# Merge-gate weights split into high and low halves by ScalarE and GpSimd, and the gates' products made of three single-pass terms

## The chip, the cores and the metric

The kernel runs on all 8 cores of one Trainium2 chip, each core with its own 128 rows of the output and no exchange between cores. The metric is the device time of the slowest core in microseconds (us). A core has TensorE (PE in the profile, with PEld for the loads of the stationary operand), VectorE (DVE), ScalarE (ACT), GpSimd (POOL), and SyncE (SP), which issues nearly all transfers in one fixed order.

## The reference

One decoder layer on 1024 rows of 1024 features, float32 throughout. Three mixers (convolution, sparse attention, gated recurrence) read the same normalized rows `h`; each result is weighted by a sigmoid gate which is itself a projection of `h`:

```python
h = rms_norm(x, norm_mix) * (1.0 + sc1) + sh1
u = h @ w_in                       # inputs of the three mixers
gm_conv, gm_nsa, gm_lru = split(sigmoid(h @ w_merge + b_merge), 3)
merged = gm_conv * y_conv + gm_nsa * y_nsa + gm_lru * y_lru
x = x + g1 * (merged @ w_out)
h2 = rms_norm(x, norm_ffn) * (1.0 + sc2) + sh2
a, b = split(h2 @ w_ffn_in, 2)
x = x + g2 * ((silu(a) * b) @ w_ffn_out)
```

The change touches `h @ w_merge`: a product of 128 own rows x 1024 with 1024 x 3072.

## The kernel before

**Work and stages.** A core computes keys, values and the recurrence for up to 1024 positions, but the merge gates, the attention's queries, the merge and the feed-forward only for its own 128 rows. In order of time: normalization and transposes of `x`; projections over all positions with the recurrence beside them; `conv_in`; then, for own rows, the projections `lg` and `q` (eight weight units, `whole_two`); then the attention, eight heads as steps `u` = 0 to 7; then the merge, `w_out`, and the feed-forward in 11 blocks.

**Units and rings.** Weights arrive as units of 512 KB (128 partitions x 1024 float32), in the order of the list `UNITS`, into a ring of nine buffers `RAWU` (four more, `RAWX`, from the feed-forward on). SyncE's `load_unit` waits until TensorE has used the unit that lay in that buffer before: the first gate unit takes the buffer of `a3`, the next four those of `lg0` to `lg3`, then those of `q0` to `q3`, and the gate unit with index n (from 9 on) that of the gate unit n - 9. SyncE's program is in order, so a wait there holds back all later transfers.

**Two ways to multiply float32.** `whole_two` (line 1066) multiplies float32 by float32: the profile shows two matmul records for each product of 128x128 by 128x512. The other way, used by the feed-forward (`by_two`, line 1049) and the projections over all positions, splits both operands: ScalarE writes a rounded copy of the unit (`make_hi`, line 343, type float32r, into a ring `HIU`), VectorE writes the remainder over the raw unit (`make_low`, line 349, into `LOU`, the same bytes as `RAWU`), and TensorE adds three products, high x high, low x high and high x low, in one pass each.

**The attention stage, around the change.** The gates' products are used as filling work for TensorE: `FILL` gives each of the steps 0 to 5 one half of one branch's gates, four units of two products, in four parts spread over the step (`fill`). Parts 0 and 1 of step 0 run ahead of `scores(0)`. The sum gathers in PSUM bank 7; VectorE's `used` (line 1679) adds the bias and frees the bank with `fill_used`, for which part 0 of the next step waits. Around it, in each step, TensorE makes the scores of the next head (line 1106), turns the probabilities (line 1115) and multiplies them with the values (line 1127). VectorE does `maxima(u + 1)` (lines 1628, 1630), for u < 4 twelve taps of the convolution (line 1520), `weights`, two to five rows of the modulation (`mod_row`, line 1329), `used` and `outputs` (lines 1648 to 1650). ScalarE does the exponentials (line 756) and the copies of turned probabilities (line 765). Each `mod_row` reads a 512 KB row from three buffers `MP`; SyncE issues a row (line 459) only when VectorE has finished the row three before it, and the unit loads behind it in SyncE's program wait as well.

**The entrance of the stage.** TensorE makes `lg` (four units), then `q0` and `q1`, then transposes `LGTOK` (line 1080), which ScalarE's `put(LGTOK...)` (line 634) has copied out of PSUM, then `q2`, `q3`, a small product (line 1084), the transposes of `q`, two parts of the first gate, and `scores(0)`. VectorE meanwhile runs the taps of the first pair of channel groups and `KL` (line 1601).

GpSimd only builds tables in the first 9 us and has nothing to do after that.

Of the kernel before, what the change touches and what calls it, by code (L numbers as in the profile page):

```python
# [18 lines left out]
F32 = mybir.dt.float32  # L19
# [5 lines left out]
P = 128  # L25
# [68 lines left out]
WHOLE = ("w1", "mod", "lg", "q", "gate_", "out_", "wo") + CONV_UNITS  # L94
# [8 lines left out]
def slots(units, n, extra, extra_first, lent=()):  # L103

    slot, before, count, last = {}, {}, {}, {}
    ring = list(range(n))
    for u in units:
        if lent and u == AT["ks"]:
            ring = [i for i in ring if i not in lent]
        if u == AT["fi00"]:  # L110
            more = list(range(n, n + extra))
            ring = list(lent) + ring
            ring = more + ring if extra_first else ring + more
        i = ring.pop(0)
        ring.append(i)
        slot[u] = i
        if i in last:
            before[u] = last[i]
        count[u] = count.get(last.get(i), 0) + 1
        last[i] = u  # L120
    return slot, before, count
# [10 lines left out]
def build(nc):  # L132
# [17 lines left out]
    with ctx:  # L150
# [51 lines left out]
        OWN_ROWS = OWNH[:, :, HALO:NCV]  # L202
        BM = at("BM", [P, D], F32, 58.5)
# [57 lines left out]
        def sm(a, n):  # L261
# [22 lines left out]
            ln_rec ln_rstd ln_norm ln_tanh ln_silu y_full att_hi att_lo merged_step mp_used g1_mm g1_ready g2_mm g2_ready  # L284
# [60 lines left out]
        def make_low(dve, name):  # L345
# [4 lines left out]
                              ALU.subtract).then_inc(s["w_lo"], 1)  # L350

        def wait_unit(pe, name):

            pe.wait_ge(s["w_lo"], SPLIT.index(AT[name]) + 1)
# [194 lines left out]


        @block.scalar
        def _(act):
# [179 lines left out]
            act.wait_ge(s["lru_done"], CC)  # L732
            act.activation(KH[:], KALL[:], ACT.Copy).then_inc(s["att_hi"], 1)
            put(LGTOK[:], 0, HW, unit_used("lg3"), "lg_out")
# [43 lines left out]
            MERGE_GATE_AT = (2, 4, 7)  # L778
            exps(0)
            for u in range(NST):  # L780

                turned_p(u, 0)
                turned_p(u, 1)
                if u == 5:
# [6 lines left out]
                turned_p(u, 2)  # L791
                turned_p(u, 3)
                if u < NST - 1:
                    exps(u + 1)
                if u - 1 in OI:
                    turned_o(u - 1)
# [68 lines left out]
        def _(pe):  # L865
# [275 lines left out]
            def fill(job, part):  # L1141
# [7 lines left out]
                if kind == "gate":  # L1149
                    whole_two(PS[:, 7, :], f"gate_{job[1]}{job[2]}", OWN_ROWS, part, KT)  # L1150
                    return
# [144 lines left out]
        def _(dve):  # L1296
# [311 lines left out]

            taps(0, 22, 24)
# [289 lines left out]
```

## Time and profile before

| | |
|---|---|
| median of the runs | 508.89 us (2 runs, 505.61 to 512.18) |
| the profiled execution, own time | 494.67 us |
| its span on the slowest core (core 2) | 492.9 us (the cores: 475.1 to 492.9) |
| busy on core 2 | PE 88%, PEld 67%, DVE 71%, ACT 45%, POOL 1% |
| mean DMA rate on core 2 | 220 GB/s, 108.65 MB in all |
| matmuls of line 1066 on `OWNH` (`lg`, `q` and the gates) | 128 records, 62.6 us |

The profiled execution is one run, 14.2 us below the median; its shares and durations are used, and the sum is then set on the median. "Busy" counts an engine's instructions; a chain of waits follows the work that ended last back from the end. The steps of the attention stage can be told by the twelve score matmuls of line 1106 at the start of each.

### The profile page before, as it was taken

To read this page: it belongs to the slowest core of one execution; us is meant where nothing else is said; L and a number is where in the kernel's file an instruction comes from. 1 tells how busy PE (TensorE), PEld (TensorE's weight loads), DVE (VectorE), ACT (ScalarE), POOL (GpSimd) and SP (SyncE) were. 2 spreads that over 40 slices of the span, in tenths; PEclk is the share of its full clock that TensorE was granted. 3 is DMA by queue.
4 is the path that set the end of the run, shared out by engine and by line. 5 is a ranking of instruction groups with operands and counts; after the bars stand their busy time and mean duration, and the time that the engine had idled before them with its cause. 6 is when DMAs were issued, how large, how long until landed. Compare 5 with 4: busy or idle time off the path is not lost.

```text
span 492.9 us, 5498 instructions; the slowest of 8 cores (475.1 to 492.9 us)
## 1 busy us (share of the span) xinstructions
PE 436.2 (88%) x1931; PEld 328.2 (67%) x1931; DVE 348.0 (71%) x647; ACT 220.3 (45%) x332; POOL 6.5 (1%) x24
## 2 busy tenths in 40 slices
PE   0556999999998299999999989999996999999994
PEld 0435888877796188566766666766444888888873
DVE  3779996565499806999987748575244797887755
ACT  2357342202463537333334241262246776765751
POOL 5000000000000000000000000000000000000000
PEclk9979999999999789998999995999997888888887
DMA  8999641417413906997679896868697999999911
GB/s 180 342 324 315 172 156 44 127 44 170 129 47 116 218 25 205 320 336 257 198 225 311 241 295 198 283 174 274 197 295 261 272 325 334 313 334 324 327 66 43
DMA packets 34571, 108.65 MB, mean 220 GB/s; under 512 B 7536, under 2 KB 8432, under 8 KB 34544
## 3 DMA queue, kind: packets, MB, share of 16 engines
q1 hardware_dynamic: 30384, 107.28, 69.8%
q10 hardware_dynamic: 4160, 1.03, 1.5%
q8 instruction: 15, 0.25, 0.2%
q14 instruction: 12, 0.10, 0.1%
HBM read 106.74 MB, written 0.52 MB: 218 GB/s over the span
## 4 chain that ended last, share of the span: by engine, by line
PE 83%; DMA 7%; DVE 5%; ACT 2%; issue 2%; SPq 0%; DVEq 0%; ACTq 0%
PE PS L1066 19%; PE PS L1049 14%; PE PS L935 10%; PE PS L892 9%; PE PS L1281 6%; PE PS L1127 5%; PE PS L1106 4%; PE PS L993 4%; DMA X<-x 3%; PE PS L1115 3%; PE PS L958 3%; DMA ST<-ST 2%; DMA WM<-mod 2%; PE PS L970 1%; PE PS L1175 1%
## 5 line engine op out<-in xcount | busy, mean ns | idle before, releaser
L1066 PE MATMUL PS<-RAWU,OWNH 128*128 128x512 f32 x128 | 62.6, 622 | 0.0
L765 ACT ACTIVATE PT<-PS 128x512 f32<-128x512 f32 (+1 forms) x32 | 16.6, 542 | 71.2 <-PE PS L1115 71.2
L349 DVE TENSOR_TENSOR LOU<-RAWU,HIU 128x1024 fp32r<-128x1024 f32 x37 | 44.0, 1221 | 3.1 <-ACT HIU L343 3.0
L1329 DVE CUSTOM_DVE_ANT_0 MP<-MP,CROW,COLS 128x1024 f32<-128x1024 f32 x24 | 30.4, 1281 | 12.6 <-DMA MP<-mod_rest 12.3
L343 ACT ACTIVATE HIU<-RAWU 128x1024 fp32r<-128x1024 f32 x37 | 37.3, 1051 | 3.1 <-DMA RAWU<-units 3.1
L1066 PEld LDWEIGHTS PS<-RAWU,OWNH 128*128 128x128 f32 x128 | 23.4, 199 | 20.2 <-issue 19.8
L884 PE MATMUL PS<-IDENT,X 128*128 128x128 f32 x64 | 12.6, 369 | 24.1 <-DVE X L1316 24.1
L1127 PEld LDWEIGHTS PS<-V,PT 128*128 128x128 f32 x208 | 26.5, 192 | 8.9 <-issue 7.8
L1520 DVE SCALAR_TENSOR_TENSOR CACC<-CVI,COLS,CACC 128x128 f32<-128x128 f32 x120 | 32.3, 346 | 0.0
L892 PE MATMUL PS<-HH,HIU 128*128 128x512 f32 x64 | 26.4, 413 | 3.9 <-DVE HL L1361 3.8
L884 PEld LDWEIGHTS PS<-IDENT,X 128*128 128x128 f32 x64 | 10.7, 193 | 25.7 <-issue 15.5
L1127 PE MATMUL PS<-V,PT 128*128 128x64 f32 x208 | 26.2, 269 | 0.6 <-ACT PT L765 0.6
L892 PE MATMUL PS<-HL,HIU 128*128 128x512 f32 x64 | 25.9, 404 | 0.0
L892 PE MATMUL PS<-HH,LOU 128*128 128x512 f32 x64 | 25.8, 404 | 0.0
L1049 PE MATMUL PS<-LOU,H2H 128*128 128x512 f32 x56 | 24.1, 431 | 0.0
L349 DVE TENSOR_TENSOR LOX<-RAWX,HIU 128x1024 fp32r<-128x1024 f32 x15 | 18.0, 1222 | 8.6 <-ACT HIU L343 8.6
L1049 PE MATMUL PS<-HIU,H2H 128*128 128x512 f32 x52 | 23.0, 443 | 1.0 <-issue 1.0
L935 PE MATMUL PS<-HH,HIU 128*128 128x512 f32 (+1 forms) x96 | 22.9, 381 | 0.0
L1329 DVE CUSTOM_DVE_ANT_0 WM<-WM,CROW,COLS 128x1024 f32<-128x1024 f32 x16 | 20.2, 1280 | 3.7 <-DMA WM<-mod 3.7
L1049 PE MATMUL PS<-HIU,H2L 128*128 128x512 f32 x52 | 22.8, 438 | 0.0
L349 DVE TENSOR_TENSOR LOU<-RAWU,HIX 128x1024 fp32r<-128x1024 f32 x18 | 21.2, 1221 | 1.6 <-ACT HIX L343 1.6
L935 PE MATMUL PS<-HH,LOU 128*128 128x512 f32 (+1 forms) x96 | 21.2, 363 | 0.0
(255 smaller groups left out, 949.2 us busy)
## 6 DMA issues: line engine op xcount, KB each, us to landing
RAWU<-units SPq DMA_DIRECT2D x119, 512.0 KB, 7.1
MP<-mod_rest SPq DMA_DIRECT2D x24, 512.0 KB, 7.8
RAWX<-units SPq DMA_DIRECT2D x21, 512.0 KB, 6.8
WM<-mod SPq DMA_DIRECT2D x16, 512.0 KB, 11.6
X<-x SPq DMA_DIRECT2D x8, 512.0 KB, 12.6
RAWU<-mod_rest SPq DMA_DIRECT2D x8, 512.0 KB, 6.3
BM<-b_merge SPq DMA_DIRECT2D x3, 512.0 KB, 7.0
ST<-ST ACTq DMA_DIRECT2D x4, 252.0 KB, 8.8
```

The costliest lines, as they stand in the source:

```text
L343: act.activation(high_half(name), raw(name), ACT.Copy).then_inc(s["w_hi"], 1)
L349: dve.tensor_tensor(low_half(name), raw(name), high_half(name).bitcast(F32), ALU.subtract).then_inc(s["w_lo"], 1)
L884: last = pe.transpose(out, X[:, i, k * P:(k + 1) * P], IDENT[:])
L892: ins = pe.matmul(PS[:, c + 4 * half, :], w[:, k % 2, c * P:(c + 1) * P], h[:, k, positions(half)], start=(k == 0 and n == 0), stop=(k == ...
L935: last = pe.matmul(out, w[:, k, :], h[:, k, a:a + n], start=(i == 0), stop=(i == 3 * KT - 1))
L993: last = pe.matmul(PS[:, bank + h, 0:NCV], w[:, k, :], OWNH[:, k, :], start=(k == 0), stop=(k == KT - 1))
L1049: last = pe.matmul(out, h[:, k, :], w[:, i, cols], start=(n == 0), stop=(n == len(terms) - 1))
L1066: last = pe.matmul(out, h[:, k, :], w[:, i, :], start=(k == 0), stop=(k == nk - 1))
L1127: last = pe.matmul(PS[:, 6, br * HD:(br + 1) * HD], PT[0:m, (NG * u + k) % 2, n - 4 * k, :], v, start=(n == 0 or TILES[n - 1][0] != br), s ...
L1281: last = pe.matmul(PS[:, 6 + h, :], y[:, i % 2, f, :], w[:, 0, h * HW:(h + 1) * HW], start=(i == 0 and f == 0 and n == 0), stop=(i == NF - ...
L1329: return dve.tensor_tensor_reduce(w, w, CROW[:], 1.0, bias, ALU.mult, ALU.add, out)
L1520: ins = dve.scalar_tensor_tensor(CACC[:, c, :], src, w, CACC[:, c, :], ALU.mult, ALU.add)
```

## The change

The gate units leave the list `WHOLE` and so get a high and a low half. ScalarE makes the high halves of all 24 gate units (`hi` at given places of its program: two ahead of `put(LGTOK...)`, one ahead of `exps(0)`, one behind it, and four in each of the steps 0 to 4). GpSimd makes all 24 low halves with the same `make_low`, counted by a semaphore of its own. The own rows are split once, `OWH` by ScalarE and `OWL` by VectorE, into a region that is free by then. Four buffers of the ring `HIU` serve the gates, and the feed-forward's order of buffers changes accordingly. TensorE's `fill` calls `by_two` instead of `whole_two`: six matmuls in place of two float32 products for each unit. Loads and their order are the same.

```diff
-WHOLE = ("w1", "mod", "lg", "q", "gate_", "out_", "wo") + CONV_UNITS
+WHOLE = ("w1", "mod", "lg", "q", "out_", "wo") + CONV_UNITS
@@ slots
+        if lent and u == AT["gate_lru00"]:
+            ring = [0, 1, 2, 3]
         if u == AT["fi00"]:
-            ring = list(lent) + ring
+            ring = [4, 5, 0, 1, 2, 3] if lent else ring
@@ build
+        OWH = at("OWH", [P, KT, P], F32R, 128)
+        OWL = at("OWL", [P, KT, P], F32R, 132)
@@ make_low
             dve.tensor_tensor(low_half(name), raw(name), high_half(name).bitcast(F32),
-                              ALU.subtract).then_inc(s["w_lo"], 1)
+                              ALU.subtract).then_inc(s["gw_lo" if name.startswith("gate_") else "w_lo"], 1)
@@ wait_unit
-            pe.wait_ge(s["w_lo"], SPLIT.index(AT[name]) + 1)
+            n = SPLIT.index(AT[name]) + 1
+            if name.startswith("gate_"):
+                pe.wait_ge(s["gw_lo"], n - SPLIT.index(AT["gate_lru00"]))
+            elif AT[name] > AT["gate_lru00"]:
+                pe.wait_ge(s["w_lo"], n - 24)
+            else:
+                pe.wait_ge(s["w_lo"], n)
@@ gpsimd, behind the tables
+            for name in UNITS[AT["gate_lru00"]:AT["out_lru00"]]:
+                make_low(pool, name)
@@ scalar
             act.wait_ge(s["lru_done"], CC)
+            act.activation(OWH[:], OWN_ROWS, ACT.Copy).then_inc(s["own_hi"], 1)
             act.activation(KH[:], KALL[:], ACT.Copy).then_inc(s["att_hi"], 1)
+            gate_units = UNITS[AT["gate_lru00"]:AT["gate_lru00"] + 24]
+            hi(gate_units[0])
+            hi(gate_units[1])
             put(LGTOK[:], 0, HW, unit_used("lg3"), "lg_out")
...
+            hi(gate_units[2])
             exps(0)
+            hi(gate_units[3])
             for u in range(NST):
+                ahead = gate_units[4 * u + 4:4 * u + 8]
                 turned_p(u, 0)
                 turned_p(u, 1)
+                for name in ahead[0:1]:
+                    hi(name)
...
                 turned_p(u, 2)
+                for name in ahead[1:2]:
+                    hi(name)
                 turned_p(u, 3)
                 if u < NST - 1:
                     exps(u + 1)
+                for name in ahead[2:4]:
+                    hi(name)
@@ tensor, fill
                 if kind == "gate":
-                    whole_two(PS[:, 7, :], f"gate_{job[1]}{job[2]}", OWN_ROWS, part, KT)
+                    if job == FILL[0][0] and part == 0:
+                        pe.wait_ge(s["own_lo"], 1)
+                    by_two(PS[:, 7, :], f"gate_{job[1]}{job[2]}", OWH, OWL, part)
                     return
@@ vector, behind KL
+            def own_low():
+                dve.wait_ge(s["own_hi"], 1)
+                dve.tensor_tensor(OWL[:], OWN_ROWS, OWH[:].bitcast(F32), ALU.subtract).then_inc(s["own_lo"], 1)
+
+            own_low()
             taps(0, 22, 24)
```

## Rows read from the trace of the kernel before

**Rows 1.** The page, chain of waits: shares of the span by engine.
```profile
PE 83%; DMA 7%; DVE 5%; ACT 2%; issue 2%; SPq 0%; DVEq 0%; ACTq 0%
```
**Rows 2.** Core 2, two stretches of 10 us, steps 1 to 5: busy by engine.
```profile
core 2: us, PE busy (x) PEld busy (x) DVE busy (x) ACT busy (x) POOL busy (x), PEclk, DMA share, GB/s
100.00:110.00 10.00, 10.00 (x45) 8.26 (x44) 6.66 (x11) 0.86 (x1) 0.00 (x0) 1.00 0.09 35
...
230.00:240.00 10.00, 10.00 (x56) 7.49 (x55) 9.79 (x30) 3.25 (x8) 0.00 (x0) 0.94 0.31 109
...
235.76:249.98 14.22, 14.22 (x73) 9.78 (x73) 12.36 (x35) 5.66 (x16) 0.00 (x0) 1.00 0.67 216
249.98:264.50 14.52, 14.52 (x76) 9.90 (x72) 11.39 (x33) 4.33 (x10) 0.00 (x0) 1.00 0.94 276
264.50:278.87 14.37, 14.37 (x74) 9.93 (x74) 10.87 (x32) 5.56 (x12) 0.00 (x0) 1.00 0.93 275
278.87:296.60 17.73, 15.41 (x82) 10.75 (x80) 9.82 (x23) 5.56 (x12) 0.00 (x0) 0.98 0.97 273
296.60:316.62 20.02, 20.02 (x81) 13.83 (x81) 12.12 (x27) 4.87 (x11) 0.00 (x0) 0.76 0.81 239
```
**Rows 3.** Chain of waits, core 2: start, length, what; several stretches.
```profile
99.70 10.93 PE PS L935 x48
...
209.97 0.44 PE PS L1080 x4
210.41 3.44 PE PS L1066 x8
...
294.28 2.32 issue
296.60 4.71 PE PS L1106 x12
```
**Rows 4.** Split instructions of line 343 and line 349, page part 5.
```profile
L349 DVE TENSOR_TENSOR LOU<-RAWU,HIU 128x1024 fp32r<-128x1024 f32 x37 | 44.0, 1221 | 3.1 <-ACT HIU L343 3.0
L343 ACT ACTIVATE HIU<-RAWU 128x1024 fp32r<-128x1024 f32 x37 | 37.3, 1051 | 3.1 <-DMA RAWU<-units 3.1
```
**Rows 5.** Loads of the second and the thirteenth gate unit, time to landing.
```profile
L445 SPq DMA_DIRECT2D RAWU<-units x1: 328/328/328, 201.4 to 201.4; - x1
DMA to landing us min/median/max: 11.4/11.4/11.4
...
L445 SPq DMA_DIRECT2D RAWU<-units x1: 431/431/431, 237.0 to 237.0; - x1
DMA to landing us min/median/max: 4.5/4.5/4.5
```
**Rows 6.** ScalarE in order of time: start, length, idle before.
```profile
206.58 0.60 ACT L634 ACTIVATE LGTOK<-PS 128x512 f32<-128x512 f32 x1 [0.41 <-PE PS L1066]
```
**Rows 7.** GpSimd in order of time: the one selection over 1024 columns.
```profile
4.62 1.04 POOL L545 TENSOR_SCALAR_AFFINE_SELECT BS<-BS 128x1024 f32<-128x1024 f32 x1
```
**Rows 8.** VectorE in order of time, before and beside that selection.
```profile
4.54 0.17 DVE L1304 TENSOR_SCALAR COLS<-COLS 128x8 f32<-128x8 f32 x1
4.74 0.94 DVE L1307 TENSOR_SCALAR COLS<-COLS 128x4 f32<-128x4 f32 x1
```
**Rows 9.** VectorE's two costliest groups in step 3 (264.50 to 278.87).
```profile
L1329 DVE CUSTOM_DVE_ANT_0 MP<-MP,CROW,COLS 128x1024 f32<-128x1024 f32 x3 | 3.8, 1279 | 0.0
L1520 DVE SCALAR_TENSOR_TENSOR CACC<-CVI,COLS,CACC 128x128 f32<-128x128 f32 x12 | 3.2, 351 | 0.0
```
**Rows 10.** VectorE in order of time at the entrance and in steps 0, 4.
```profile
217.64 3.76 DVE L1520 SCALAR_TENSOR_TENSOR CACC<-CVI,COLS,CACC 128x128 f32<-128x128 f32 x14
222.38 1.23 DVE L1628 CUSTOM_DVE_ANT_0 PB<-PS,BS 128x1024 f32<-128x1024 f32 x1 [0.89 <-PE PS L1107]
...
236.54 0.68 DVE L1679 TENSOR_TENSOR GM<-PS,BM 128x512 f32<-128x512 f32 x1
...
293.95 1.28 DVE L1329 CUSTOM_DVE_ANT_0 MP<-MP,CROW,COLS 128x1024 f32<-128x1024 f32 x1 [4.34 <-DMA MP<-mod_rest]
```

More of the change, by code:

```diff
@@ L283, in build @@
             att_mx att_ex att_tg att_ev att_pg att_oo att_step small_mm small_used g_diag fill_used gm_ready ln_sq
-            ln_rec ln_rstd ln_norm ln_tanh ln_silu y_full att_hi att_lo merged_step mp_used g1_mm g1_ready g2_mm g2_ready
+            ln_rec ln_rstd own_hi own_lo gw_lo ln_norm ln_tanh ln_silu y_full att_hi att_lo merged_step mp_used g1_mm g1_ready g2_mm g2_ready
             mt_mm m_out x1_ready x1_sq x1_recip x1_rstd xn_ready x2t_mm h2_plain h2_hi h2_lo
```

## The prediction

> **What bounds the kernel now.** I read the page's chain of waits first: TensorE holds 83% of it [rows 1], so a cheaper product can pay, if nothing else comes last. Then the attention stage, where the gates are, cut into stretches at the score matmuls [rows 2]. In steps 1 to 3 TensorE is busy in every microsecond of steps of 14.22, 14.52 and 14.37 us (mean 14.4), at full clock. But VectorE is close behind: 12.36, 11.39 and 10.87 us (mean 11.5). ScalarE is busy for 4.3 to 5.7 us of each, GpSimd for nothing. Step 4 takes 17.73 us, because a row of the modulation came late: VectorE waited 4.34 us for it [rows 10], TensorE then stood 2.32 us, and the next twelve score matmuls took 4.71 us [rows 3] (the granted clock of step 5 is 0.76; it had fallen towards its lower level of 1.2 GHz after the stand). So step 5 takes 20.02 us.
>
> Then the entrance of the stage, in order of time for ScalarE and VectorE. ScalarE's `LGTOK` copy starts at 206.58 and takes 0.60 us [rows 6]; TensorE transposes it at 209.97 [rows 3], 2.8 us after its end. VectorE's taps end at 221.40, and it stands only 0.89 us before `maxima(0)` at 222.38 [rows 10]. From there to the first `used`, done at 237.22 [rows 10], it hardly stands (9.79 of the 10 us from 230 [rows 2]): step 0 belongs to VectorE.
>
> **TensorE's products.** Two units are eight records of line 1066, 3.44 us [rows 3], so 1.72 us each. The new way is six single-pass matmuls. The nearest row is the projection's 48 matmuls in 10.93 us, 0.228 each [rows 3], so 1.37 us a unit: 0.35 us less. Over 24 units that is 8.4 us. The first four units lie ahead of or in step 0, which VectorE paces; there I count nothing. Steps 1 to 5 could each be 1.4 us shorter. Nothing is gained if the granted clock of these steps fell to about 0.8, but in the projections the same kind of matmul had full clock with TensorE always busy (100 to 110 us [rows 2]), so I keep 1.37.
>
> **ScalarE.** 24 high halves at 1.05 us [rows 4] and `OWH`, of the same size, at the same price. In a step that is 4.2 us beside 5.7 at most, in a step of over 13 [rows 2]; the copies of turned probabilities that come behind a high half are needed only after another gate part. Cost nothing, as long as the unit has landed. In the steps it has: the first unit for step 3 was issued at 237.0 and landed 4.5 us later [rows 5], and its high half comes in step 2, from 249.98 on [rows 2]. At the entrance it has not.
>
> **The new wait at the entrance.** The two high halves stand ahead of the `LGTOK` copy in ScalarE's program. The second gate unit takes the buffer of `lg0`, is issued at 201.4 and lands 11.4 us later, at 212.8 [rows 5]. High half 1.05, copy 0.60: `LGTOK` is ready at 214.45, not at 207.18. TensorE, done with `q1`, stands from 209.97 to about 214.5: 4.5 us, and behind it in its queue are `q2`, `q3`, the turning of `q` and the scores, for which VectorE and ScalarE wait. After a stand of 2.32 us the scores ran at half rate [rows 3]; here the two `q` units (3.44 us) could take up to 3.4 us more. `OWH` ahead of `KH` (1.05), and `own_low` on VectorE, 1.22 us by the other remainders [rows 4], are covered by the same stand.
>
> **GpSimd's low halves: price.** No row shows a two-input operation there. A one-input selection over 1024 columns took 1.04 us [rows 7]. That is the lower end. Twice that, 2.1 us, if the two inputs are read one after the other, is my value; for comparison VectorE's takes 1.22. Four in a step are 8.4 us, which GpSimd alone could do in any step. The Trainium skill, "GPSIMD Engine Reference", section "Performance versus the Vector engine", gives 4,497 ns for such an addition over 2048 columns; half of it is an estimate of 2.25 us, and the sum would then be about 2 us higher. No run here shows it yet.
>
> **GpSimd's low halves: what they block.** A VectorE instruction on 128x8 took 0.17 us just before GpSimd's selection began; the next, on 128x4, took 0.94 and ended with it, at 5.68 against 5.66 [rows 7, 8]. So the two engines exclude each other for whole instructions, at least for this kind. For VectorE's two-input kinds, which are the taps and the modulation rows, no row tells; bounds are no blocking and full blocking. I take full blocking, as the nearest row is a full one. The skill's page "SBUF — State Buffer", section "Who interferes with whom", says that a VectorE instruction with two inputs in SBUF contends with a GpSimd instruction that reads SBUF, and that the later one waits for the whole of the other. That speaks against this change; by it the sum stays as it is here, and without any such rule it would be near the first rival's.
>
> In steps 1 to 3 the excluding work is three rows, 3.8 us, and twelve taps, 3.2 us [rows 9], plus 8.4 of GpSimd: 15.4 us if everything else of VectorE (11.5 - 7.0 = 4.5 us) lies beside a low half, 19.9 us if none does. Before, the step was 14.4. The last two low halves of a step fall on the maxima, which do not exclude, so I go near the lower end: 16.2, or +1.8 a step, +5.4 us for three; ends -4.2 (no blocking: TensorE's 1.4 a step) and +16. It reaches TensorE because a late `used` holds bank 7 and late maxima hold the exponentials. SyncE's row loads slip along, as each waits for a row finished three before.
>
> At the entrance three low halves (units 0 to 2) fall among the taps: with `own_low` 1.2 + 6.3 = 7.5 us more on VectorE against a stand of 0.89 and what TensorE loses there. I take +7 for the entrance; ends 3.8 (the wait of 4.5 less VectorE's bit of slack, clock unhurt) and 8.6 (all blocked, clock low). In step 0, three more before `used` (units 3 to 5), one and a half of them beside taps: +3, ends 0 and 5.
>
> Steps 4 and 5 have no taps. Step 4 keeps four low halves (8.4) and five rows (6.4), 14.8 us, beside 17.73 now. They shorten by 1.4 each, -2.8. If the late row also came in time, it would be 3.3 (17.73 - 14.4) and about 4.5 less; I keep that as an end, since VectorE is later too.
>
> **Sum.** 7 + 3 + 5.4 - 2.8 = +12.6 us, rounded to +12. On the profiled execution's own time, 494.67, that is 507. The median of the runs shown is 14.2 above that execution; on it, 508.89 + 12 = 521 us.
>
> **Rivals.** (a) VectorE's two-input work does not wait for GpSimd. Then the entrance costs about 6 (the wait and some slow clock), steps 1 to 5 give 7.0 back: -1, 508 us. For it: no row shows the exclusion for these kinds. Against: the stretched instruction [rows 8]. The case that the products do not get cheaper, with the clock near 0.8, gives 515 and is counted here. (b) Exclusion is real but the low halves are short (1.04) or lie in VectorE's gaps of 2 to 3 us a step: entrance 6, step 0 1.5, steps 1 to 3 unchanged, the last two -2.8: +5, 514 us. (c) The other side: VectorE never blocks and the late row's stall at 294.28 goes. All 24 units pay, -8.4, steps 4 and 5 lose 3.3 and 4.5 more, the entrance costs its 4.5: -11.7, 497 us. It decides if the rows of step 4 land before VectorE wants them, now that the loads before them are freed earlier. Against it: the DMA engines' share in steps 2 to 4 is 0.93 to 0.97 [rows 2], so rows hardly come sooner, and the landing at 212.8 is no matter of luck.
>
> **How the numbers follow.** Forecast 0.49, (a) 0.27, (b) 0.18, (c) 0.06. A measurement of this kernel can tell about 2%, 10.2 us, from no change. Faster by over 2%: 0.06, (c) alone. Slower by over 2%: the forecast, 0.49 (what part of it falls short is made up by the worse ends of (b)). Within: 0.45. The forecast's own range is 514 to 534. The whole range takes in (a) and (b) down to 504 and the forecast's ends to 530.
>
> **What would show it.** The entrance: `LGTOK` copied at about 213.9 with ScalarE idle on a transfer of units before the first high halves, TensorE idle near 210. The products: 1.4 us a unit. The blocking: taps and rows on VectorE longer than 0.35 and 1.28 us where GpSimd is busy, steps 1 to 3 of 16 us with TensorE idle before gate parts or turned probabilities. Low halves of 2.1 us by the distance between starts. I am wrong if taps keep their length beside GpSimd's instructions (then (a)), if steps 1 to 3 are near 13 us, or if the two high halves found their units landed.

## The result, and the profile of the changed kernel

The changed kernel takes 521.17 us (median of eleven runs, 518.26 to 534.9). On the same chip the kernel before took 499.43 us (median of ten runs, 488.67 to 512.18). The ratio of comparable runs is 1.061 (95% interval 1.057 to 1.066): **6.1% slower**, about 30 us. The comparison leaves out executions slowed on one die by a lower granted clock, and both runs behind the 508.89 us and the profiled execution of the kernel before are of that kind. Against the rest, the kernel before takes about 491 us (521.17 / 1.0613). That the time came out at the predicted 521 is luck: the change costs 30 us and not 12, and the base was lower by about as much.

The profile page of the changed kernel (core 0): busy time by engine, and the shares of the chain of waits that ended last.

```profile
PE 431.6 (83%) x1979; PEld 337.0 (65%) x1979; DVE 387.6 (75%) x648; ACT 246.6 (48%) x357; POOL 71.7 (14%) x48
...
PE 65%; DVE 15%; DMA 13%; issue 4%; ACT 3%; SPq 0%; DVEq 0%; ACTq 0%
...
L353 POOL TENSOR_TENSOR LOU<-RAWU,HIU 128x1024 fp32r<-128x1024 f32 x24 | 65.2, 2734 | 253.2 <-ACT HIU L347 253.2
L347 ACT ACTIVATE HIU<-RAWU 128x1024 fp32r<-128x1024 f32 x61 | 62.9, 1053 | 16.6 <-DMA RAWU<-units 16.3
```

Before, TensorE held 83% of the chain, VectorE 5% and transfers 7% [rows 1]. Now VectorE holds 15% and transfers 13%. GpSimd, which did nothing in this stage, has 24 instructions with a mean span of 2.73 us (line 353). ScalarE's high halves cost what they cost before (1.05 us, [rows 4]).

**Where the time went.** The starts of the scores divide the stage. This table has the means over all eight cores, in us, worked out from the starts of the `LGTOK` transposes, of `scores(0)`, `scores(2)`, `scores(5)` and `scores(7)`, of the feed-forward's first matmul, and from the spans. The kernels of the experiments, which the next section explains, are in it too. `e8_late_triple` stands beside the kernel before, as it does the same until step 2. The rows are from several chips, and the last two from one on which the kernel before takes 496.4 us (487.7 to 491 on the others), so those two are best compared with each other.

```
kernel                start to LGTOK  to scores(0)  to scores(2)  steps 1-3  steps 4,5  to feed-forward  to the end    sum
before                         208.8           9.6          14.8       43.9       34.7             61.8       111.9  485.5
e8_late_triple                 207.8           9.6          15.2       43.6       35.0             60.5       109.5  481.2
after                          216.5          11.0          21.0       53.1       39.0             60.5       110.9  512.0
e1_entrance                    209.9           8.9          25.2       51.6       42.2             60.5       111.1  509.3
e2_small_low                   214.9          11.2          16.0       39.2       35.1             60.3       109.4  486.1
e3_both                        208.7           8.9          20.6       40.3       34.2             60.3       109.6  482.7
e5_dummy                       209.1          17.8          18.9       49.7       39.1             60.4       109.9  505.0
e10_before_no_rows             211.9          10.1          14.5       43.6       31.2             61.5       112.7  485.5
e11_both_no_rows               212.2           8.5          19.6       39.6       28.5             62.4       113.4  484.1
```

Against the kernel before, the changed one loses 7.7 us ahead of the `LGTOK` transposes, 1.4 up to `scores(0)`, 6.2 up to `scores(2)`, 9.2 in steps 1 to 3 and 4.3 in steps 4 and 5: 28.8 us, all between the entrance and step 5. Step 4 alone has 4.0 of the last 4.3 (16.9 to 20.9 us).

The chain of waits of the changed kernel, core 0 (start, length, what), has both mechanisms. Behind it stand the two GpSimd instructions that run beside its middle part (start, length, what, idle before):

```profile
199.79 1.73 PE PS L1092 x4
201.54 14.97 DMA RAWU<-units
216.53 1.06 ACT HIU L347
217.59 0.49 ACT LGTOK L647
...
218.12 1.11 PE PS L1106 x4
219.23 5.98 PE PS L1092 x8
...
245.16 7.39 DVE CACC L1548 x12
...
252.67 2.11 DVE SM L1671
...
254.80 2.27 DVE SM L1672
...
301.87 1.38 PE PS L1075 x6
...
321.14 5.21 issue
326.36 4.71 PE PS L1132 x12
```

```profile
252.32 4.72 POOL L353 TENSOR_TENSOR LOU<-RAWU,HIU 128x1024 fp32r<-128x1024 f32 x2 [0.98 <-ACT HIU L347]
```

Read it from the top. A matmul frees a buffer at 201.5, the second gate unit takes 14.97 us to land in it, ScalarE makes its high half, and only then copies `LGTOK`, which was ready long before. TensorE's transposes start at 218.12, where they started at 209.97 before (core 2, [rows 3]). Then eight records of `q` take 5.98 us, where they took 3.44: TensorE had stood 8 us, and the granted clock in the 10 us from 210 is 0.70 (in the kernel before it was 1.00 there on the same core). The middle part is VectorE's: twelve taps in 7.39 us, where 0.346 each would be 4.2, and then two instructions on three and one elements of each partition, 2.11 and 2.27 us. Each of them waited for a low half: the two low halves take 4.72 us together and end at 257.04, and the two small instructions take 4.4 and end at 257.07. A unit's six matmuls take 1.38 us. The stand before `scores(6)` is still there, 5.21 us on this core.

### The profile page after: what moved, and what is told of

Read it like the earlier page. It is cut to its first block, busy times and chain, and to the rows that moved or that the text cites. A ratio compares the mean times of both kernels' runs of the same rounds, so it can differ in the third digit from the quotient of the medians.

```text
span 517.5 us, 5668 instructions; the slowest of 8 cores (503.9 to 517.5 us)
## 1 busy us (share of the span) xinstructions
PE 431.6 (83%) x1979; PEld 337.0 (65%) x1979; DVE 387.6 (75%) x648; ACT 246.6 (48%) x357; POOL 71.7 (14%) x48
## 3 DMA queue, kind: packets, MB, share of 16 engines
q10 hardware_dynamic: 4160, 1.03, 1.7%
## 4 chain that ended last, share of the span: by engine, by line
PE 65%; DVE 15%; DMA 13%; issue 4%; ACT 3%; SPq 0%; DVEq 0%; ACTq 0%
PE PS L1075 14%; PE PS L961 10%; PE PS L918 9%; PE PS L1092 8%; DMA RAWU<-units 6%; PE PS L1309 5%; DVE CACC L1548 5%; PE PS L1019 3%; PE PS L1153 3%; PE PS L984 3%; PE PS L1132 3%; DMA X<-x 3%; DMA ST<-ST 2%; PE PS L1141 2%; DVE PB L1661 2%
## 5 line engine op out<-in xcount | busy, mean ns | idle before, releaser
L353 POOL TENSOR_TENSOR LOU<-RAWU,HIU 128x1024 fp32r<-128x1024 f32 x24 | 65.2, 2734 | 253.2 <-ACT HIU L347 253.2
L347 ACT ACTIVATE HIU<-RAWU 128x1024 fp32r<-128x1024 f32 x61 | 62.9, 1053 | 16.6 <-DMA RAWU<-units 16.3
L1548 DVE SCALAR_TENSOR_TENSOR CACC<-CVI,COLS,CACC 128x128 f32<-128x128 f32 x120 | 47.2, 468 | 0.0
L1357 DVE CUSTOM_DVE_ANT_0 MP<-MP,CROW,COLS 128x1024 f32<-128x1024 f32 x24 | 35.1, 1484 | 5.0 <-DMA MP<-mod_rest 4.7
L1075 PE MATMUL PS<-HIU,OWH 128*128 128x512 f32 x48 | 24.0, 500 | 12.7 <-DVE GM L1712 12.7
L353 DVE TENSOR_TENSOR LOX<-RAWX,HIU 128x1024 fp32r<-128x1024 f32 x15 | 18.2, 1223 | 8.8 <-ACT HIU L347 8.8
L1075 PE MATMUL PS<-HIU,H2H 128*128 128x512 f32 x52 | 21.6, 415 | 1.0 <-issue 1.0
L1505 DVE TENSOR_TENSOR RI<-RI,RA 128x1024 f32<-128x1024 f32 x4 | 4.9, 1224 | 22.9 <-ACT RA L678 22.9
L1075 PE MATMUL PS<-LOU,H2H 128*128 128x512 f32 x56 | 21.8, 390 | 0.0
L1075 PE MATMUL PS<-HIU,H2L 128*128 128x512 f32 x52 | 21.4, 411 | 0.0
## 6 DMA issues: line engine op xcount, KB each, us to landing
WM<-mod SPq DMA_DIRECT2D x16, 512.0 KB, 11.4
```

The source lines that it names most:

```text
L347: act.activation(high_half(name), raw(name), ACT.Copy).then_inc(s["w_hi"], 1)
L353: dve.tensor_tensor(low_half(name), raw(name), high_half(name).bitcast(F32), ALU.subtract).then_inc(s["gw_lo" if name.startswith("gate_") ...
L1075: last = pe.matmul(out, h[:, k, :], w[:, i, cols], start=(n == 0), stop=(n == len(terms) - 1))
L1357: return dve.tensor_tensor_reduce(w, w, CROW[:], 1.0, bias, ALU.mult, ALU.add, out)
L1548: ins = dve.scalar_tensor_tensor(CACC[:, c, :], src, w, CACC[:, c, :], ALU.mult, ALU.add)
```

## The experiments

Five of these kernels leave something out and so do not compute the layer: `e2_small_low`, `e3_both` and `e4_write_only` lack most of the low halves, and `e10_before_no_rows` and `e11_both_no_rows` lack most modulation rows. They serve to time a part. Each ratio is to the kernel before on the same chip.

**The two parts alone.** `e1_entrance` keeps the low halves on GpSimd and takes the wait out of the entrance: the first two high halves move behind the copies of the queries, and `scores(0)` runs ahead of the first two gate parts.

```diff
-            hi(gate_units[0])
-            hi(gate_units[1])
             put(LGTOK[:], 0, HW, unit_used("lg3"), "lg_out")
...
                 act.activation(QH[:, js], QS[:, js], ACT.Copy).then_inc(s["att_hi"], 1)
+            hi(gate_units[0])
+            hi(gate_units[1])
...
-            fill(FILL[0][0], 0)
-            fill(FILL[0][0], 1)
             pe.wait_ge(s["qs_ready"], GROUP)
...
             scores(0)
+            fill(FILL[0][0], 0)
+            fill(FILL[0][0], 1)
```

> The changed kernel with the first two high halves moved behind ScalarE's copies of the queries, and scores(0) put ahead of the first two gate parts on TensorE; everything else as changed. Theory A (the wait for landing units costs the entrance, and GpSimd's low halves exclude VectorE for whole instructions): LGTOK is copied at about 206.6 again and maxima(0), which moved by 12.6 us, comes 7 to 9 us earlier; the ratio to the kernel before falls from 1.061 to about 1.045. Theory B (the entrance is late because VectorE is late there, whatever ScalarE waits for): maxima(0) stays within 2 us of where it is and the ratio at 1.06.

Measured: 1.048 (1.045 to 1.051). The entrance as the change has it is worth 1.3% of 6.1%. `LGTOK` is copied at 207.0 us in the mean, where it was at 215.7, and `scores(0)` starts 8.7 us earlier. But `maxima(0)` comes only 4.2 us earlier, not 7 to 9 as expected, and 4.2 us more are lost up to `scores(2)`.

`e2_small_low` keeps the entrance and shortens GpSimd's instructions to 8 of 1024 columns; the third product of a unit uses the high half in place of the low one, so that the number of matmuls stays.

```diff
+            n = 8 if name.startswith("gate_") else UW
-            dve.tensor_tensor(low_half(name), raw(name), high_half(name).bitcast(F32),
+            dve.tensor_tensor(low_half(name)[:, 0:n], raw(name)[:, 0:n], high_half(name).bitcast(F32)[:, 0:n],
...
+                pair = lambda w: (w[0], w[0]) if name.startswith("gate_") else w
-                parts = [(halves(f"{name}{i}", 2), (2 * i, 2 * i + 1), every) for i in QK]
+                parts = [(pair(halves(f"{name}{i}", 2)), (2 * i, 2 * i + 1), every) for i in QK]
```

> The changed kernel with GpSimd's low halves made for 8 of 1024 columns only, and the third product of the gates using the high half in place of the low one: the same number of instructions, waits and matmuls, but no long GpSimd instruction. Theory A: steps 0 to 3 lose their excess; taps are back at 0.27 us each and the 128x3 operations at 0.2, steps 1 to 3 near 13 us; some 17 to 20 us of the 30 go, ratio 1.02 to 1.03, what is left is the entrance. Rival C (the time goes to the chain load, high half, low half, product, that is to waiting and to ScalarE's 24 extra instructions): no more than 5 us go, ratio 1.05.

Measured: 1.009 (1.006 to 1.012). So 5.2 of the 6.1% are GpSimd's long instructions, more than expected (1.02 to 1.03 was to be left). In the table they cost 1.4 us up to `scores(0)` (both columns), 5.0 up to `scores(2)`, 13.9 in steps 1 to 3 and 3.9 in steps 4 and 5. First VectorE's groups from 200 to 360 us (core 0) in the changed kernel, then the same in this one: line, operation, tiles and count, busy time, mean ns of one, idle before.

```profile
L1548 DVE SCALAR_TENSOR_TENSOR CACC<-CVI,COLS,CACC 128x128 f32<-128x128 f32 x116 | 46.2, 472 | 0.0
L1357 DVE CUSTOM_DVE_ANT_0 MP<-MP,CROW,COLS 128x1024 f32<-128x1024 f32 x23 | 33.8, 1493 | 5.0 <-DMA MP<-mod_rest 4.7
L1671 DVE TENSOR_TENSOR SM<-SM,GT 128x3 f32<-128x3 f32 x7 | 11.1, 1586 | 0.2
L1661 DVE CUSTOM_DVE_ANT_0 PB<-PS,BS 128x1024 f32<-128x1024 f32 x8 | 9.8, 1220 | 1.4 <-PE PS L1133 1.4
L1672 DVE TENSOR_TENSOR SM<-SM 128x1 f32<-128x1 f32 x7 | 9.6, 1374 | 0.2
```

```profile
L1359 DVE CUSTOM_DVE_ANT_0 MP<-MP,CROW,COLS 128x1024 f32<-128x1024 f32 x24 | 30.3, 1280 | 10.8 <-DMA MP<-mod_rest 10.5
L1550 DVE SCALAR_TENSOR_TENSOR CACC<-CVI,COLS,CACC 128x128 f32<-128x128 f32 x112 | 30.2, 346 | 0.0
L1663 DVE CUSTOM_DVE_ANT_0 PB<-PS,BS 128x1024 f32<-128x1024 f32 x8 | 9.8, 1223 | 2.2 <-PE PS L1135 2.2
...
L1673 DVE TENSOR_TENSOR SM<-SM,GT 128x3 f32<-128x3 f32 x8 | 1.3, 163 | 0.3
L1674 DVE TENSOR_TENSOR SM<-SM 128x1 f32<-128x1 f32 x8 | 1.3, 159 | 0.3
```

A tap goes from 472 back to 346 ns, a modulation row from 1493 to 1280, the two small operations from 1586 and 1374 to 163 and 159. The maxima, which take one operand from PSUM and one from SBUF, are 1220 and 1223: they never waited, though 24 of the 64 on all cores began beside a low half. What stretches here is the work with two operands in SBUF, whatever its size. On this core that is 15 us of taps, 5 of rows and 18.5 of small operations (11.1 - 7 x 0.163, 9.6 - 7 x 0.159), 38 us of VectorE's time.

Core 0 is not typical in how the waiting is shared. The same groups from 200 to 360 us on core 3 of the changed kernel:

```profile
L1548 DVE SCALAR_TENSOR_TENSOR CACC<-CVI,COLS,CACC 128x128 f32<-128x128 f32 x112 | 49.3, 515 | 0.0
L1357 DVE CUSTOM_DVE_ANT_0 MP<-MP,CROW,COLS 128x1024 f32<-128x1024 f32 x23 | 49.2, 2164 | 3.2 <-DMA MP<-mod_rest 3.0
...
L1671 DVE TENSOR_TENSOR SM<-SM,GT 128x3 f32<-128x3 f32 x8 | 3.3, 410 | 0.3
```

There the rows have 20 us of waiting, the taps 19 and the small operations 4. Worked out in the same way for every core (200 to 360 us, each instruction's length less the median of its kind in `e2_small_low`), the small operations have 4 to 18.5 us (8.7 in the mean), the rows 12.3 and the taps 15.6, and the sum is 30 to 44 us, 36.6 in the mean. So the cores agree better on the sum than on which instruction waits.

`e3_both` is both edits together. It asks whether the cheaper products then pay.

> Both edits together: entrance as before the change, low halves of 8 columns with the high half in the third product. Theory A: what is left is TensorE's gain, 0.35 us a unit, and perhaps the late row's stall: ratio 0.975 to 0.99. Rival C: 1.03 or more, since ScalarE's instructions and the chain of waits are all still there.

Measured: 1.002 (0.999 to 1.005). **A miss:** nothing is left to gain. The products do pay: steps 1 to 3 take 40.3 us, where the kernel before takes 43.9. The gain is spent elsewhere; the chain of waits, core 4, shows where:

```profile
219.59 4.71 PE PS L1134 x12
...
224.72 6.61 PE PS L1076 x18
231.33 2.57 PE PS L1134 x12
...
295.31 2.73 issue
298.04 4.71 PE PS L1134 x12
```

`scores(0)` takes 4.71 us at the low clock, `scores(1)` 2.57 at the high one, and the three units between them 6.61 instead of 4.14 (18 x 0.23). In the kernel before, two gate parts lay ahead of `scores(0)`, where TensorE waits for the chain of `q` anyway; ahead of the scores their place saved 0.7 us (9.6 to 8.9), behind them they cost 5.8 (14.8 to 20.6). A stand before `scores(6)` is there as before, 2.73 us on this core.

**Exclusion, or low halves that come late?** `e5_dummy` is the kernel before with 24 GpSimd instructions, each released when TensorE has used the gate unit four before; ScalarE waits for the last of them only behind the stage.

```diff
+            pool.wait_ge(s["lru_done"], CC)
+            for n in range(24):
+                pool.wait_ge(*unit_used(UNITS[AT["gate_lru00"] + n - 4]))
+                pool.tensor_tensor(SCR[:], CROW[:], CROW[:], ALU.subtract).then_inc(s["scr"], 1)
+                pool.wait_ge(s["scr"], n + 1)
```

> The kernel before the change, with nothing of the change in it, and 24 GpSimd instructions of 128x1024 with two inputs added (a constant row minus itself into a scratch tile nobody reads), each released when TensorE has used the gate unit four before. Theory A (exclusion of VectorE's two-input work by GpSimd's, for whole instructions): some 0.9 us of VectorE's time for each, as in the changed kernel; taps stretch where they run; 15 to 25 us in all, ratio 1.03 to 1.05. Rival C (the extra time comes from the chain of high and low halves): 1.00 to 1.005, as nothing waits for these instructions.

Measured: 1.049 (1.040 to 1.057). The exclusion alone, with no product, no high half and no wait of the entrance changed, costs 4.9%. That `e2_small_low` gave back about as much (5.2%) is in part chance, as the time is lost elsewhere: 8.2 us ahead of `scores(0)`, where the first of these instructions meet the taps, and 5.8 in steps 1 to 3. VectorE, core 1, in order of time, and then GpSimd (start, length, what, idle before):

```profile
211.54 12.57 DVE L1528 SCALAR_TENSOR_TENSOR CACC<-CVI,COLS,CACC 128x128 f32<-128x128 f32 x22
...
246.08 1.58 DVE L1638 TENSOR_SCALAR SM<-SM 128x3 f32<-128x3 f32 x1
```

```profile
211.43 7.81 POOL L554 TENSOR_TENSOR SCR<-CROW 128x1024 f32<-128x1024 f32 x4 [202.64 <-PE PS L1074]
220.90 8.73 POOL L554 TENSOR_TENSOR SCR<-CROW 128x1024 f32<-128x1024 f32 x2 [1.66 <-PE PS L1074]
...
245.75 1.89 POOL L554 TENSOR_TENSOR SCR<-CROW 128x1024 f32<-128x1024 f32 x1 [3.98 <-PE PS L1074]
```

The same 22 taps take 5.86 us on the same core of the kernel before. Here four GpSimd instructions of together 7.81 us run among them. The waiting is mutual: two GpSimd instructions from 220.90 on span 8.73 us, while one that meets little takes 1.89. Work on one tensor can wait too: the 128x3 operation at 246.08, with one tensor and no second, began beside the GpSimd instruction of 245.75 and ended with it. It takes 0.70 us in the mean of the 64 on all cores, where it takes 0.17 in `e2_small_low`.

**Reading or writing?** `e4_write_only` is `e2_small_low` with two memory fills of 128x1024 ahead of each shortened low half.

```diff
             for n, name in enumerate(UNITS[AT["gate_lru00"]:AT["out_lru00"]]):
+                pool.wait_ge(s["w_hi"], SPLIT.index(AT[name]) + 1)
+                for m in range(2):
+                    pool.memset(SCR[:], 0.0).then_inc(s["scr"], 1)
+                    pool.wait_ge(s["scr"], 2 * n + m + 1)
                 make_low(pool, name)
```

> The small low halves, but ahead of each of them GpSimd fills a scratch tile of 128x1024 twice with zeros (it writes and reads nothing), with the same third product as before it; entrance as in the changed kernel. If GpSimd excludes VectorE's two-input instructions only where it reads SBUF (Theory A as the page on SBUF has it), the taps keep 0.27 us and the ratio lies within 0.01 of that of the small low halves alone, plus what two fills of some 1 us add to the wait of the first gate parts. If any long GpSimd instruction excludes VectorE, taps and 128x3 operations stretch by the fills' length, and the ratio is near 1.05.

Measured: 1.012 (1.009 to 1.014), within 0.3% of `e2_small_low`, though GpSimd is busy for 45.7 us more. Its groups on GpSimd and on VectorE, core 0:

```profile
L565 POOL MEMSET SCR<- 128x1024 f32 x48 | 45.7, 953 | 237.2 <-ACT HIU L348 235.8
...
L1555 DVE SCALAR_TENSOR_TENSOR CACC<-CVI,COLS,CACC 128x128 f32<-128x128 f32 x114 | 30.8, 344 | 0.0
L1670 DVE TENSOR_SCALAR SM<-SM 128x3 f32<-128x3 f32 x8 | 2.3, 290 | 0.3
...
L1678 DVE TENSOR_TENSOR SM<-SM,GT 128x3 f32<-128x3 f32 x8 | 1.3, 162 | 0.3
```

The taps and the small two-operand work keep their length. One kind doesn't: the 128x3 operation on one tensor takes 290 ns (170 in `e2_small_low`). The Trainium skill, "SBUF — State Buffer", section "Who interferes with whom", says that a VectorE instruction with two inputs in SBUF contends with a GpSimd instruction that reads, and not with one that only writes, and that whichever comes second waits for the whole of the first. The 344 and 162 ns here, and the 1586 ns of the changed kernel, agree.

**VectorE makes the low halves itself.** `e6_dve_low` is the changed kernel with GpSimd idle.

```diff
-            for name in UNITS[AT["gate_lru00"]:AT["out_lru00"]]:
-                make_low(pool, name)
...
             own_low()
+            low(gu[0])
+            low(gu[1])
...
                     maxima(u + 1)
+                for name in (gu[3:4] if u == 0 else gu[4 * u + 2:4 * u + 4]):
+                    low(name)
...
+                for name in gu[4 * u + 4:4 * u + 6]:
+                    low(name)
                 weights(u)
```

(`low(gu[2])` stands behind `maxima(0)`, ahead of the next taps.)

> The changed kernel with all 24 low halves made by VectorE, at the points of its program where their high halves are due; GpSimd idle, entrance as changed. 24 times 1.22 us are 29 us of VectorE's own time, in place of 24 GpSimd instructions of 2.7. Theory A: VectorE paces step 0 (two to four more low halves, +4) and steps 1 to 3 become 11.5 + 4.9 = 16.4 us, 2 more than before, with 11 from the entrance: ratio near 1.035 to 1.045, better than with GpSimd, because a low half costs VectorE 1.2 us instead of up to 2.7 of standing. If GpSimd's low halves were mostly hidden, this is slower than the changed kernel (over 1.06).

Measured: 1.049 (1.042 to 1.056), a little above what was expected. VectorE's taps are back at 344 ns, its rows at 1281, and its 24 low halves take 28.4 us (1218 ns each): 28 us of its own work cost less than the same work given to an engine that had nothing to do.

**Can the small operations be kept clear?** `e12_weights_first` is `e1_entrance` with `weights(u)` right behind the maxima, ahead of the taps.

```diff
                     maxima(u + 1)
+                weights(u)
...
-                weights(u)
                 rows_first = len(MOD_STEP[u]) - ROWS_LATE[u]
```

> The changed kernel with the entrance as before (ratio 1.048), and in each step VectorE's three small operations of `weights` moved ahead of the twelve taps. In the changed kernel the two of them with two inputs take 1.59 and 1.37 us on average in place of 0.16, as they stand where GpSimd waits for the end of the taps. If it is only the place: they fall to 0.2 to 0.5 us and 1 to 3 us a step come back in steps 0 to 3, ratio 1.025 to 1.04. If each low half excludes VectorE for its whole length wherever it falls, the wait moves to the taps and rows, and the ratio stays within 1.043 to 1.053.

Measured: 1.049 (1.044 to 1.053), against 1.048 for `e1_entrance`. VectorE's groups, core 0, 200 to 360 us:

```profile
L1548 DVE SCALAR_TENSOR_TENSOR CACC<-CVI,COLS,CACC 128x128 f32<-128x128 f32 x112 | 45.1, 476 | 0.1
L1357 DVE CUSTOM_DVE_ANT_0 MP<-MP,CROW,COLS 128x1024 f32<-128x1024 f32 x24 | 41.1, 1730 | 4.9 <-DMA MP<-mod_rest 4.9
...
L1671 DVE TENSOR_TENSOR SM<-SM,GT 128x3 f32<-128x3 f32 x8 | 3.4, 421 | 0.3
L1672 DVE TENSOR_TENSOR SM<-SM 128x1 f32<-128x1 f32 x8 | 1.3, 160 | 0.3
```

On the same core of `e1_entrance` the four means are 487, 1550, 918 and 428 ns. The small ones fall (the second to its own length, 160), and the rows rise to 1730. In the mean of all cores the small ones' waiting falls from 9.5 to 4.2 us and the rows' rises from 7.5 to 11.7. The wait moves to whatever two-operand instruction stands there, and the time is the same.

**The late rows.** The prediction gave steps 4 and 5 a gain of 2.8 us. `e8_late_triple` does the split only for the eight units of these steps, with the low halves on VectorE and the entrance of before.

```diff
-WHOLE = ("w1", "mod", "lg", "q", "out_", "wo") + CONV_UNITS
+WHOLE = ("w1", "mod", "lg", "q", "gate_lru", "gate_conv", "out_", "wo") + CONV_UNITS
...
-                ahead = gate_units[4 * u + 4:4 * u + 8]
+                ahead = gate_units[4 * u + 4:4 * u + 8] if u >= 3 else []
```

(`OWH` moves to step 2, `own_low()` to step 3, and the low halves stand in `e6_dve_low`'s places from step 3 on.)

> Only the eight gate units of steps 4 and 5 are split and multiplied in three terms, where VectorE has no taps; their low halves are made by VectorE (two in step 3, four in step 4, two in step 5), and the entrance is that of the kernel before. Theory A: steps 4 and 5 give 1.4 us each on TensorE, and two low halves and the rest of the own rows (3.7 us) just fit the 3.5 us that VectorE stands in step 3: ratio 0.993 to 1.000. If the late row alone sets the end of step 4, only step 5 pays: 0.997 to 1.002.

Measured: 1.001 (0.997 to 1.004). Steps 4 and 5 take 35.0 us against 34.7, with eight cheaper units in them. It is not VectorE's making of low halves: in `e2_small_low` and `e3_both`, where no engine makes long ones, these steps take 35.1 and 34.2. Three kernels say why. `e7_rows_late` is the kernel before with two more of step 4's rows behind TensorE's need (`ROWS_LATE = [1, 1, 1, 1, 4, 2, 1, 1]`).

> The kernel before the change with one number edited: in step 4 VectorE does four of its five modulation rows behind the first gate sum and the mean of the convolution, not two. The stand of TensorE ahead of scores(6) (2.3 us in the profile of before, and then a slow clock, together near 6 us in a step of 20) waits for that mean. Theory A: the stand goes and the clock stays up, 3 to 6 us, ratio 0.988 to 0.994. Other possibility: the rows, still late, now hold the maxima of the next step, and nothing is gained (ratio 1.00).

Measured: 1.017 (1.012 to 1.022). **A miss:** the stand in step 4 goes, and comes back larger. The chain, core 2:

```profile
294.51 2.60 PE PS L1106 x12
...
309.94 6.96 issue
316.90 4.71 PE PS L1106 x12
```

`scores(6)` starts at 294.51 (296.60 before, [rows 3]) and at the high clock, 2.60 us, but TensorE stands 6.96 us ahead of `scores(7)`. The stand of step 4 has moved to step 5: placing the late rows later only moves what they hold up.

`e10_before_no_rows` takes the cause away: it loads only the first three of these 24 rows and uses them again. `e11_both_no_rows` does that on top of `e3_both`.

```diff
                 if n >= NMP:
-                    sp.wait_ge(s["mp_used"], KT + n - NMP + 1)
-                else:
-                    sp.wait_ge(s["lru_done"], CC)
+                    return
+                sp.wait_ge(s["lru_done"], CC)
...
-                dve.wait_ge(mp_loaded[i % NMP], 16 * (i // NMP + 1))
+                dve.wait_ge(mp_loaded[i % NMP], 16)
```

> The kernel before the change, but only the first 3 of the 24 late modulation rows are loaded; VectorE works on those three again and again and never waits for one. It takes 21 transfers of 512 KB and SyncE's waits for rows away. It is the base for the next run. Theory D (late rows end steps 4 and 5, whatever the gates cost): the stand ahead of scores(6) and the slow clock behind it go, 4 to 7 us, ratio 0.985 to 0.992. If the stand has another cause: 0.995 to 1.00.

> The same leaving out of row loads in the version that had both the entrance as before and low halves of 8 columns (third product with the high half), which came out at 1.002 although TensorE's products are 0.34 us cheaper for each unit. Theory D: with no late row, steps 4 and 5 keep their 1.4 us too, and this lies 4 to 7 us (0.8 to 1.4%) under the base run without rows. Other possibility E: the gain is lost at the entrance (scores(0) at a slow clock, as the first two gate parts no longer cover VectorE) and the two runs lie within 0.3% of each other.

Measured: 0.990 (0.985 to 0.994) and 0.987 (0.983 to 0.992). The first is as expected: without late rows steps 4 and 5 take 31.2 us instead of 34.7 (steps 1 to 3 are alike, 43.6 and 43.9), and no core stands before `scores(6)`. The second misses one theory's 0.8 to 1.4% and agrees with the other's. One step of each, core 0, first of `e10_before_no_rows`, then of `e11_both_no_rows`:

```profile
279.70 2.30 PE PS L1105 x12
...
285.02 1.72 PE PS L1065 x4
...
295.19 2.60 PE PS L1105 x12
```

```profile
280.23 2.30 PE PS L1133 x12
...
285.20 1.38 PE PS L1075 x6
...
294.38 2.60 PE PS L1133 x12
```

Both steps are TensorE's from end to end, 15.49 us (295.19 - 279.70) and 14.15 us. That is 1.34 a step, four units of 0.34. In the table steps 1 to 5 give 6.7 us (43.6 + 31.2 against 39.6 + 28.5). It goes back in two places: 3.5 us net between the `LGTOK` transposes and `scores(2)` (10.1 + 14.5 against 8.5 + 19.6), by the low clock and the units moved behind `scores(0)`, and 1.6 us behind `scores(7)` (61.5 + 112.7 against 62.4 + 113.4). What makes that last part longer, these runs don't settle. The granted clock of the two is nearly the same there (0.89 and 0.88 from 400 to 480 us, core 0).

## Why the prediction was right in its direction and wrong in its size

- **The products: right.** 1.37 us a unit predicted, 1.38 measured; 1.4 us a step less predicted, 1.34 measured where nothing else bounds a step.
- **The wait at the entrance: right in kind, and its term too small.** The prediction took the landing of the second gate unit from one core, 11.4 us [rows 5]. On core 0 of the kernel before the same load took 14.9 us. In the changed kernel it took 14.97 there, 16.20 on core 2 and 11.44 on core 3. `LGTOK` was to be copied at 213.9; it was at 217.49 on core 0, and between 211.6 and 219.0 on all. Up to `scores(0)` the loss is 9.1 us in the mean (7.7 without GpSimd's long instructions, `e2_small_low`); +7 was taken, and 8.6 was its upper end. The low clock of the two `q` units was foreseen as "up to 3.4" and costs 2.5 on core 0 (5.98 - 3.44), and 0.8 to 2.6 by core. The loads issued at that time on the other cores of the kernel before, 11.2 to 15.0 us, would have said that 11.4 is the short end.
- **That VectorE's two-input work waits for whole GpSimd instructions: right.** The prediction chose full blocking on one stretched instruction [rows 8]; rival (a) said the opposite, and `e2_small_low` and `e5_dummy` decide against it. A 128x3 operation that takes 2.11 us beside a low half, and 0.16 without one, has waited for most of it. The stretched instruction of [rows 8] was of another kind, on one tensor, so it did not show this by itself.
- **What it costs: the step that failed.** The prediction let a good part of the low halves run beside VectorE work that does not wait. In steps 1 to 3 it hid 3.7 of 8.4 us a step (19.9 - 16.2), which leaves VectorE 4.7 us of waiting; in step 0 it hid half of three low halves; and in steps 4 and 5 it hid all of them. Measured over the eight cores, VectorE's instructions wait for 6.2 us in each of the steps 1 to 3 (18.5 in all), and VectorE stands for 1.0 us besides (17.7 us a step are 10.5 of its own work, 6.2 of waiting and 1.0 of standing). Step 0 with its first part cost 6.2 us and not 3, and steps 1 to 3 cost 9.2 and not 5.4. Over the stage 36.6 of the 57 us of low halves (24 x 2.36) came back as VectorE's waiting. Among it are the operations of `weights(u)` on 128x3 and 128x1, which the prediction had in "everything else", at their 0.16 us: they wait for 4 to 18.5 us by core in the changed kernel, as a wait is not proportional to the work that waits. But they are not the cause by themselves: in `e12_weights_first` they wait for less than half as long as in `e1_entrance`, and the time is the same.
- **The length of a low half.** 2.1 us was taken. Two back to back in the changed kernel take 4.72, so 2.36 each, and 76 of the 192 on all cores take between 2.33 and 2.45; the mean span, with GpSimd's own waiting in it, is 2.73 on core 0. So the term was 0.26 us too small, 1.0 us in a step with four. The estimate from the Trainium skill, "GPSIMD Engine Reference", section "Performance versus the Vector engine", was 2.25: nearer, and 5% short. (The instruction of `e5_dummy`, which reads one tile twice, takes 1.89.)
- **Steps 4 and 5: the largest single miss.** -2.8 forecast, +4.3 measured. Two things were left out. First, the exclusion was put at nothing there, although the prediction itself counted five rows and four low halves in step 4: without GpSimd's long instructions steps 4 and 5 take 35.1 us (`e2_small_low`), with them 39.0. In step 4 VectorE's rows wait for 5.1 us and its small operations for 1.6 (mean of all cores). Second, a step that ends on a late row has no gain to give: with cheaper products and no long GpSimd instruction TensorE only waits (35.1 and 35.0 us in `e2_small_low` and `e8_late_triple`, against 34.7). Its stand before `scores(6)`, 1.2 us in the mean of all cores of the kernel before, is 2.6 and 2.7 there, and 3.2 in the changed kernel. With the rows taken out of the question the gain is there (31.2 to 28.5 us). Rival (c) had named this row as what decides, and it decides against.
- **The sum.** Its terms add up to +12.6, which was rounded to +12. The lower end of the entrance, 3.8, is 3.6 by its own numbers (4.5 - 0.89). The upper ends (8.6, 5 and 16, less 2.8) make about +27, while 534 and 530 us were given as the upper bound: even they do not reach the 30 us, as steps 4 and 5 had no upper end.
- **The base.** +12 us was put on 508.89, although the profiled execution took 494.67; the comparison stands on about 491. The ratio that was forecast is 1.024, the measured one 1.061.

Taken together by the comparisons, the 6.1% are 5.2 for the exclusion, 0.7 for the entrance without it (`e2_small_low` against `e3_both`; with the low halves there it is 1.3), and 0.2, which is nothing that can be measured, for the split with neither. Of the kernels that compute the same, none beats the one before, and one comes even: `e8_late_triple`, 1.001.

## What to carry to other kernels

An idle GpSimd is not free room beside a busy VectorE: here nearly two thirds of the time of its two-input instructions (36.6 of 57 us) became waiting of VectorE. The price is paid by whichever two-operand VectorE instruction meets one, a 128x1 as much as a 128x1024, so take GpSimd's whole time as VectorE's, and subtract only what surely falls on VectorE's gaps or on work that does not wait. Moving one waiting instruction aside gave nothing. And read more than one core before a kind of instruction is blamed. Before a wait for a transfer is put into the program of an engine that works in order, read that transfer's landing on every core, and ask what stands behind the wait. Work that is made cheaper pays only where it ends last: here it had covered another chain's waiting (two gate parts ahead of the scores) and a late transfer (steps 4 and 5), and both came to light when it shrank.

## What the runs showed of the hardware

- Two-operand VectorE work in SBUF waits for a GpSimd instruction that reads, and GpSimd's for VectorE's: on core 0 128x3 from 163 to 1586 ns in the mean, 128x128 taps from 346 to 472, rows from 1280 to 1493; on core 3 the rows took 2164 and the 128x3 410. Two GpSimd instructions spanned 8.73 us among taps (`e5_dummy`, core 1).
- With one operand in PSUM it does not: the maxima take 1220 and 1223 ns.
- A 128x3 operation on one tensor can wait as well: 0.70 us in the mean in `e5_dummy`, 0.17 in `e2_small_low`.
- A two-input instruction of 128x1024 takes GpSimd 2.36 us as a low half and VectorE 1.22 (`e6_dve_low`). With one tile as both inputs it takes GpSimd 1.89.
- GpSimd's fills of 128x1024, 953 ns each, leave two-operand work alone (344 and 162 ns), but a 128x3 operation of VectorE on one tensor took 290 ns instead of 170. Which of its forms do that, no run here tells.
- After a stand of 2.73 us (`e3_both`, core 4) or of 5.21 us (the changed kernel, core 0) the twelve matmuls of `scores(6)` take 4.71 us, where they take 2.60 without a stand (`e7_rows_late`, `e10_before_no_rows`). So the stand of 2.73 us costs 4.8.
